# Column sums of four norms by a wide product with ones, the root on the full width, first weights in quarters, six output blocks on GpSimd

## The edit

For norms 1 to 4 the stationary operand of the sum is the full 128 x 128 of ones and `acc` is streamed, so that the sum comes out on every partition for each token; ScalarE takes the root of it from PSUM, and VectorE does the inverse and the Newton step on the full width of tokens; the spread is dropped for these four (norm 0 keeps it). In norm 4 the last three blocks of squares are added by TensorE in PSUM, and the last block is squared by VectorE. The first weight block is loaded and converted in four quarters, the first one by VectorE; the last two pieces of the input are issued by SyncE. Warm-up products go from 15 to 11. GpSimd multiplies six blocks of the first half of the output (scaled beforehand by ScalarE) besides the three of the second. The diff, without declarations of tiles and semaphores and repeated lines:

```diff
 NY_POOL = 3
+NY_DVE = 2
+SQ_PE = 3
 NGT = 4
-WARM_PRODUCTS = 15
+WARM_PRODUCTS = 11
 IDLE_PRODUCTS = 7
 V_BY_VECTOR = {"mv": (1, 3), "gv": (0, 1, 3)}
...
-    out = {11: [("rsum", 3)], 13: [("rspread", 3), ("yout", 0)], 14: [("yout", 1), ("yout", 2)],
-           15: [("yout", n) for n in range(3, 5)]}
+    out = {11: [("rsum", 3)], 13: [("yout", n) for n in range(NY_DVE)]}
     for i in range(4):
-        unit("pgate", i, {n: out.get(2 * i + n, ()) for n in range(2)}, before=(("rspread", 2),) if i == 0 else ())
+        unit("pgate", i, {n: out.get(2 * i + n, ()) for n in range(2)})
...
         unit("pgate", i, {n: out.get(2 * i + 4 + n, ()) for n in range(2)}, before=(("rroot", 3),) if i == 4 else ())
-    sched += [("rsum", 4), ("rspread", 4)]
+    sched += [("rsum", 4), ("rroot", 4)]
...
 MID = {("mq", 1, 0): {4: ("rspread", 0)},
-       ("up", 0, 0): {KT - 1: ("rsum", 1)}, ("up", 0, 1): {4: ("rspread", 1)},
-       ("pgate", 0, 0): {KT: ("rspread", 2)}}
+       ("up", 0, 0): {KT - 1: ("rsum", 1)}}
...
+        sq3 = at("sq3", [P, T], F32, FS + 4800)
+        sqp = [sq2, af, sq3]
...
+        def sums_of(n, j):
+
+            k, (lo, hi) = bank_of[j], SPANS[n - 3] if n >= 3 else (0, T)
+            if n >= 3:
+                return aux[:, k, 0:hi - lo], lo, hi
+            assert bank_of[j + 1] == k + 1
+            return aux[:, k:k + 2, 0:HALF], lo, hi
...
-                    sp.dma_start(wraw[:, 0, 0:UW // 2], ins["w_in"][0, :, 0:UW // 2]).then_inc(raw_first, 16)
-                    sp.dma_start(wraw[:, 0, UW // 2:], ins["w_in"][0, :, UW // 2:]).then_inc(raw_in[0], 16)
+                    for q in range(4):
+                        sp.dma_start(wraw[:, 0, quarter(q)], ins["w_in"][0, :, quarter(q)])\
+                            .then_inc(raw_first[q] if q < 3 else raw_in[0], 16)
+                        if q == 1:
+                            for n in (3, 4):
+                                k0, k1 = X_PIECES[n]
+                                sp.dma_start(xT[:, k0:k1, :], ins["xT"][:, k0:k1, :]).then_inc(x_in[n], 16)
...
-            pool.wait_ge(rs_ready, 5)
-            lo, hi = SPANS[1]
-            for k, (_, n) in enumerate(PLE_ORDER[KT:KT + NY_POOL]):
-                pool.wait_ge(y_pre, k + 1)
+            pool.wait_ge(rs_ready, 4)
+            for g, (a, n) in enumerate(PLE_ORDER[NY_DVE:KT + NY_POOL]):
+                lo, hi = SPANS[a]
+                if a == 0:
+                    pool.wait_ge(y_scaled, g + 1)
+                else:
+                    pool.wait_ge(y_pre, g - (KT - NY_DVE) + 1)
+                    pool.wait_ge(rs_ready, 5)
                 nc.gpsimd.tensor_tensor(yt[:, n, lo:hi], yt[:, n, lo:hi], rsv[:, lo:hi], ALU.mult)\
                     .then_inc(yp_ready, 1)
...
+                j = job_at[("rsum", n)]
+                if n in (1, 2):
+                    for a in range(2):
+                        nc.tensor.matmul(bank(j + a)[:, 0:HALF], ones[:, :], acc[:, a * HALF:(a + 1) * HALF],
+                                         start=True, stop=True).then_inc(aux_ready, 1)
+                    return
+                if n >= 3:
+                    lo, hi = SPANS[n - 3]
+                    b = bank(j)[:, 0:hi - lo]
+                    mm = nc.tensor.matmul(b, ones[:, :], acc[:, lo:hi], start=True, stop=n == 3)
+                    for g in range(2 * KT - SQ_PE, 2 * KT) if n == 4 else ():
+                        if g < 2 * KT - 1:
+                            pe.wait_ge(h3_sq, g + 1)
+                        else:
+                            pe.wait_ge(last_sq, 1)
+                        mm = nc.tensor.matmul(b, ones[:, :], sqp[g % 3][:, lo:hi], start=False, stop=g == 2 * KT - 1)
+                    mm.then_inc(aux_ready, 1)
...
                 for c in chunks_of(n):
...
-                        if c == 0:
-                            pe.wait_ge(h3_sq, 2 * KT)
-                        mm = nc.tensor.matmul(b[0:ln, c:c + 1], sqp[(2 * KT - 1) % 2][:, t0:t0 + ln], ones[:, 0:1],
-                                              start=False, stop=True)
+                    mm = nc.tensor.matmul(b[0:ln, c:c + 1], acc0[:, t0:t0 + ln], ones[:, 0:1], start=True, stop=True)
                 mm.then_inc(aux_ready, 1)
 
             def rspread(n):
 
                 pe.wait_ge(rs_diag, n + 1)
...
-                    mm = nc.tensor.matmul(b[:, 0:full - lo], ones[:, :], d[:, lo:full], start=True, stop=True)
-                    if hi > TP:
-                        mm = nc.tensor.matmul(b[:, TP - lo:hi - lo], ones[0:TS, :], d[0:TS, TP:], start=True, stop=True)
-                    mm.then_inc(aux_ready, 1)
-                    if n == 4:
...
-                    return
+                j, d = job_at[("rspread", n)], sq[:, 1]
                 nc.tensor.matmul(bank(j), ones[:, :], d[:, 0:TP], start=True, stop=True).then_inc(aux_ready, 1)
...
                     if k == 0:
                         pe.wait_ge(hi_first, 1)
-                    elif k == KT // 2:
+                    elif k in (2, 4):
+                        pe.wait_ge(hi_next, k // 2)
+                    elif k == 6:
                         pe.wait_ge(split_hi, 1)
-                        pe.wait_ge(split_lo, 1)
-                    pe.wait_ge(a_hi, k + 1)
-                    pe.wait_ge(a_lo, k + 1)
-                    for n in range(2):
-                        col = (2 * k + n) * P
-                        for x in (ahi, alo):
+                    for x, ready in ((ahi, a_hi), (alo, a_lo)):
+                        pe.wait_ge(ready, k + 1)
+                        for n in range(2):
+                            col = (2 * k + n) * P
                             for a in range(2):
                                 nc.tensor.matmul(ps[:, t + n, a, 0:HALF], whi[:, 0, col:col + P],
                                                  x[:, k, a * HALF:(a + 1) * HALF],
                                                  start=k == 0 and x is ahi, stop=False)
-                    if k == 0:
-                        pe.wait_ge(lo_first, 1)
...
             def rsum(n, j):
 
-                ms, y, t = stat[:, 0, :], rscol[:, :] if n == 0 else stat[:, 1, :], stat[:, 2, :]
-                b = job(j)
...
+                if n:
+                    if n < 3:
+                        rroot(n)
+                    return
...
             def rroot(n):
 
-                ms, y, t = stat[:, 0, :], rscol[:, :] if n == 0 else stat[:, 1, :], stat[:, 2, :]
-                c0, c1 = chunks_of(n)[0], min(chunks_of(n)[-1] + 1, NC)
                 dve.wait_ge(ms_root, n + 1)
+                if n:
+                    j = job_at[("rsum", n)]
+                    x, lo, hi = sums_of(n, j)
+                    y, t = rsv[:, lo:hi], cv[:, lo:hi]
+                    link(V.reciprocal(y, y))
+                    link(V.scalar_tensor_tensor(t, y, -0.5 / D, y, ALU.mult, ALU.mult))
+                    free(V.scalar_tensor_tensor(like(n, t), x, EPS * D, like(n, t), ALU.add, ALU.mult), j)
+                    dve.wait_ge(aux_free[bank_of[j]], use_of[j])
+                    if n < 3:
+                        dve.sem_inc(aux_free[bank_of[j + 1]], 1)
+                    link(V.scalar_tensor_tensor(y, t, 1.5, y, ALU.add, ALU.mult))
+                    dve.sem_inc(rs_ready, 1)
+                    return
+                y, t = rscol[:, :], stat[:, 2, :]
                 link(V.reciprocal(y, y))
                 link(V.scalar_tensor_tensor(t, y, -0.5, y, ALU.mult, ALU.mult))
...
-                if n >= 3:
-                    lo, hi = SPANS[n - 3]
-                    free(V.tensor_copy(out[:, lo:hi], job(j)[:, 0:hi - lo]), j)
-                    dve.wait_ge(aux_free[bank_of[j]], use_of[j])
-                    dve.sem_inc(rs_ready, 1)
-                    return
-                free(V.tensor_copy(out[:, 0:TP], job(j)), j)
-                i = V.tensor_copy(out[:, TP:], job(j + 1)[:, 0:TS])
...
@@ -1305,11 +1345,14 @@
                         lo_half(len(units) - 2, 1)
                     if g >= 1:
                         merge_ple(g - 1)
-                    if g >= 2:
+                    if 2 <= g < 2 * KT - SQ_PE + 2:
                         sum_square(g - 2)
                     if g == 2 * KT - 1:
                         merge_ple(g)
-                        sum_square(g - 1)
+                        dve.wait_ge(h3_new, 2 * KT)
+                        n = PLE_ORDER[g][1]
+                        V.tensor_tensor(sqp[g % 3][:, lo:hi], h3[:, n, lo:hi], h3[:, n, lo:hi], ALU.mult)\
+                            .then_inc(last_sq, 1)
...
-                if g in (KT - 1, 2 * KT - 2):
+                if g in (KT - 1, 2 * KT - SQ_PE - 1):
...
+                    dve.wait_ge(raw_first[0], 16)
+                    V.tensor_copy(whi[:, 0, quarter(0)], wraw[:, 0, quarter(0)]).then_inc(hi_first, 1)
...
                         dve.wait_ge(a_hi, k + 1)
                         V.scalar_tensor_tensor(alo[:, k, :], xT[:, k, :], gains[:, NORM_MIX, k:k + 1],
```

(197 more changed lines are left out.)

## What the kernel has to compute

```python
def rmsnorm(x, g):
    return x * lax.rsqrt(jnp.mean(x * x, axis=-1, keepdims=True) + EPS) * g

a = rmsnorm(h, W['norm_mix_g'][i])                 # norm 0
mix, C, n, m, Sf = token_mixers(a, W, i, ...)      # a @ w_in, then mLSTM and GLA
h = h + mix
c = rmsnorm(h, W['norm_ffn_g'][i])                 # norm 1
f, cv = conv_ffn(c, W, i, cv0[i])                  # c @ w_up, conv, silu, @ w_down
h = h + f
e = rmsnorm(h, W['norm_ple_g'][i])                 # norm 2
h = h + sigmoid(e @ W['w_ple_gate'][i]) * (p[i] @ W['w_ple_proj'][i])
y = rmsnorm(h, W['final_norm_g'])                  # norms 3 and 4: tokens 256 to 575, then 0 to 255
```

## The kernel as it stood

| what | value |
|---|---|
| median of three runs | 1200.26 us |
| the profiled execution's own time | 1199.77 us |
| its span in the profile | 1197.8 us |
| TensorE busy | 1179.2 us (98%) |
| VectorE busy | 739.5 us (62%) |
| ScalarE busy | 371.1 us (31%) |
| GpSimd busy | 2.3 us, 7 instructions |
| mean traffic of the DMA queues | 116 GB/s |

### Its profile

How to read it: one execution, slowest core, us unless ns; L and a number is a source line. 1 busy time by engine, 2 the same in 40 slices (tenths; PEclk the granted TensorE clock), 3 DMA queues, 4 the chain that set the end, 5 groups by cost and what they waited for, 6 DMA issues and landing times.

```text
span 1197.8 us, 21821 instructions
## 1 busy us (share of the span) xinstructions
PE 1179.2 (98%) x9289; PEld 1141.4 (95%) x9289; DVE 739.5 (62%) x1323; ACT 371.1 (31%) x506; POOL 2.3 (0%) x7
## 2 busy tenths in 40 slices
PE   9999999999999999999999999999999999999996
PEld 8999999999999999899999999999999999999995
DVE  6855568665877755564556567676666653323677
ACT  6233332232343322232343223322322321111544
POOL 0000000000000000000000000000000000000000
PEclk9999999999999999999999999999999999999998
DMA  6331332412122266453443441122222133222232
GB/s 217 108 142 71 106 106 89 142 72 91 68 100 104 97 234 233 169 184 130 152 140 124 170 166 71 71 83 94 71 79 99 60 127 129 83 92 93 71 107 79
DMA packets 48768, 138.43 MB, mean 116 GB/s; under 512 B 5364, under 2 KB 24948, under 8 KB 39584
## 3 DMA queue, kind: packets, MB, share of 16 engines
q1 hardware_dynamic: 16296, 89.39, 21.3%
q10 hardware_dynamic: 32376, 47.66, 11.5%
HBM read 113.15 MB, written 23.81 MB: 114 GB/s over the span
## 4 chain that ended last, share of the span: by engine, by line
PE 91%; issue 3%; DVE 3%; ACT 1%; DMA 1%; ACTq 0%; POOL 0%; DVEq 0%; POOLq 0%
PE ps L750 61%; PE ps L756 9%; PE ps L859 6%; PE ps L865 3%; PE ps L777 2%; PE aux L1056 1%; DMA xT<-in_xT 1%; PE aux L1013 1%; PE aux L1066 1%; PE aux L975 1%; PE aux L1003 1%; PE aux L1072 1%; PE aux L969 1%; PE aux L910 0%; ACT whi L1841 0%
## 5 line engine op out<-in xcount | busy, mean ns | idle before, releaser
L750 PE MATMUL ps<-ahi,whi 128*128 128x288 f32 x1536 | 333.4, 299 | 0.2 <-issue 0.2
L750 PE MATMUL ps<-alo,whi 128*128 128x288 f32 x1536 | 330.1, 297 | 0.0
L750 PEld LDWEIGHTS ps<-ahi,whi 128*128 128x128 f32 x1536 | 248.1, 189 | 4.2 <-issue 1.5
L750 PEld LDWEIGHTS ps<-alo,whi 128*128 128x128 f32 x1536 | 247.4, 189 | 0.0
L1117 DVE TENSOR_TENSOR wlo<-wraw,whi 128x2048 fp32r<-128x2048 f32 (+1 forms) x82 | 176.1, 2147 | 79.9 <-ACT whi L1841 75.8
L1841 ACT ACTIVATE whi<-wraw 128x2048 fp32r<-128x2048 f32 (+1 forms) x87 | 156.5, 1799 | 152.3 <-PE ps L750 104.2
L750 PE MATMUL ps<-ahi,wlo 128*128 128x288 f32 x800 | 171.2, 296 | 0.0
L750 PEld LDWEIGHTS ps<-ahi,wlo 128*128 128x128 f32 x800 | 128.8, 189 | 0.0
L756 PE MATMUL ps<-ahi,wlo 128*128 128x288 f32 x736 | 105.6, 296 | 0.0
L756 PEld LDWEIGHTS ps<-ahi,wlo 128*128 128x128 f32 x736 | 100.7, 189 | 0.0
L750 PE MATMUL ps<-aclo,whi 128*128 128x288 f32 x336 | 72.0, 296 | 0.0
(11 more groups left out here) (385 smaller groups left out, 1686.8 us busy)
## 6 DMA issues: line engine op xcount, KB each, us to landing
wraw<-in_w_in SPq DMA_DIRECT2D x31, 1024.0 KB, 5.0
wraw<-in_w_up SPq DMA_DIRECT2D x21, 1024.0 KB, 4.8
gate_scratch<-stg ACTq DMA_DIRECT2D x32, 288.0 KB, 3.2
gt<-gate_scratch ACTq DMA_DIRECT2D x32, 288.0 KB, 3.4
wraw<-in_w_pgate SPq DMA_DIRECT2D x6, 1024.0 KB, 4.8
wraw<-in_w_down SPq DMA_DIRECT2D x8, 704.0 KB, 4.0
wraw<-in_w_down SPq DMA_DIRECT2D x8, 640.0 KB, 3.9
out_C_s<-st ACTq DMA_DIRECT2D x16, 256.0 KB, 2.7
```

The lines of the kernel that those rows point to most:

```text
L750: mm = nc.tensor.matmul(ps[:, t % 2, a, 0:HALF], w, x(k)[:, a * HALF:(a + 1) * HALF], start=f, stop=e)
```

## Measured

The kernel now needs 0.97% more time.

The changed kernel is slower: median 1213.35 us over eight runs, against 1199.59 us for the kernel before in the same session; the ratio over all runs is 1.0097, with a 95% interval of 1.0072 to 1.0121 (the ratio of the two medians alone is 1.0115). Two of the eight runs took 1202.6 us, the others 1212.7 to 1214.1 us; the mean granted clock of those two, 0.988, is that of the others (0.987 to 0.989); four more runs in a later session lay between 1212.5 and 1214.2 us (ratio 1.0113, 1.0097 to 1.0130). The profiled run is one of the many near 1213 us: own time 1213.37 us, span 1211.6 us, 13.8 us longer than the span before.

A forecast was written before the change was run, and what follows sets the result against it. TensorE, 98% busy, was taken to bound the kernel. Start 1.0, second and third norm 2.2 and end 2.8 made 6.0 us off 1200.26, less 0.5 us for hand-overs: 1194.8 us, range 1191.8 to 1197.8.

The forecast's parts named there:

- the price of the root: End of the kernel, after the last root: four passes over 256 columns at 0.41 us each, about as long as the narrow root with its diagonal.
- I expect no new wait in front of TensorE: Second and third norm: VectorE's root becomes four passes over 576 columns but no longer waits for a spread.
- the way to the slow side: Wide roots put 3 us more on VectorE three times, delaying weight splits and slot releases: about 1203 us; slower 0.04.
- The term of the wide sums: Second and third norm: the ten narrow products go, about 1.1 us saved each, 2.2 us together.
- The term of the end: After the last root: spread and copy go, GpSimd starts some 2.5 us earlier; 2.8 us saved with the 0.3 us.
- Six blocks on GpSimd: End: six blocks of the first half on GpSimd and fewer accumulations on VectorE give perhaps 0.3 us.
- The start: First real product, begun at 7.86, should begin 1 to 2 us earlier with a quarter converted by VectorE; 1.0 us counted.
- the right wait: Start: the first column sum waited 0.78 us for VectorE's accumulation, a chain expected to move forward by only about 1 us.

## Afterwards

### Why the prediction was wrong

The main cause of the loss is VectorE's reciprocal on the full width of tokens. It takes 3.75 us for 576 columns, 2.15 us for 320 and 1.75 us for 256, where the column form inverted five columns in 0.19 us. With these four reciprocals replaced by multiplications by 1.0 the changed kernel fell from 1213.35 to 1203.07 us, and with four reciprocals of the same widths added and nothing else the kernel before rose from 1199.22 to 1211.31 us.

- **The step that failed first** was the price of the root: "four passes over 256 columns at 0.41 us each", read off the scaling of output blocks, a multiplication, and applied to a reciprocal. At the norm at the end, which has that width, three of the four passes took 0.42 to 0.43 us and the reciprocal 1.75 us. This alone ate 1.3 us of the 2.8 us counted there. No wide reciprocal stood in the trace of before, only ones of four or five columns at 0.17 to 0.19 us, which say nothing on the cost of a column.
- **"I expect no new wait in front of TensorE"** at the two inner norms failed with it. The reason given was that the root no longer waits for a spread; but on VectorE a pass that TensorE needs stands behind the root and began only when the root had ended. At the norm before the gate TensorE waited 4.7 us for such a pass, the low part of the last feature block, and ran at about half clock for some 4 us after that (granted clock 0.57 from 1135 to 1140). In the FFN it waited 1.2 us for the first tile to be taken out. At the norm of the first half of the output, for which the prediction has no term of its own, it waited 5.3 us in the same way; there VectorE had itself stood idle for 2.91 us ahead of its passes, until ScalarE's root came. The prediction did name this as the way to the slow side, with 3 us more for each of three roots and 1203 us in all, but gave a slower kernel 4 chances in 100.
- **The term of the wide sums** (2.2 us for two norms) had its mechanism right as far as TensorE's products go: the wide products took 1.13 us, and the narrow ones and the spread went. With only the wide sums and the wide root left, the reciprocals replaced, the kernel took 1198.22 us beside 1199.65 us. So this term and the one of the end together were worth 1.4 us where 5.0 had been counted. In that kernel TensorE was busy 5.0 us less than before but idle 3.6 us more, since even with plain passes the full-width root on ScalarE and VectorE made it wait. That the 5.0 us of busy time equal the sum of the two terms is chance: 2.8 us of the sum were counted for the end, where TensorE is busy for only 3.8 of the 13.2 us.
- **The term of the end** (2.8 us) came to nothing. The stretch from the last tile to the end took 13.3 us after and 13.2 us before: the spread went, the reciprocal came, and the five scalings of VectorE took 3.56 us instead of 2.05 us beside GpSimd. GpSimd began its last blocks 1.2 us sooner after the last tile, not 2.5 us, and VectorE's scalings now ended after it. With the reciprocals replaced, the six blocks back on VectorE and the start of before, the stretch took 12.6 us, 0.6 us less than before.
- **Six blocks on GpSimd** were counted as a gain of some 0.3 us together with fewer accumulations. With them put back on VectorE the time fell by 3.5 us. While GpSimd ran, VectorE's additions of two SBUF tiles took about 1 us instead of 0.42 us, in a stretch where TensorE waited for VectorE. ScalarE's scaling of these blocks also put off its root, by 0.45 us in VectorE's wait; the share of each is open.
- **The start** (the first weight block in quarters, two input pieces issued by another engine, fewer warm-up products) was counted as 1.0 us faster and was slower: put alone into the kernel before, it took 1200.78 us beside 1199.22 us. In the changed kernel TensorE began 0.70 us earlier, but the first column sum, which ends that stretch, came 1.2 us later: ScalarE waited 1.61 us for the third quarter, and its squares, from which the sum is made, began at 16.23 us instead of 14.67 us. Which part of the new start puts the chain off most was not separated. The prediction had the right wait in view and moved it the wrong way.

The three costs (10.3, 3.5 and 1.6 us) add up to the loss and the 1.4 us that the rest gains. Not explained are two of the twelve runs of the changed kernel, which took 1202.6 us.

### What to carry to other kernels

Before an operation is moved from a narrow to a wide form, look for a row of that very operation at that width; a reciprocal is not priced by a multiplication, and by these prices it is best taken where the data is narrowest, ahead of the spread. Work taken off the busiest engine is worth its time only if the engine that gets it has room at that place: here VectorE is 62% busy on average, and yet it is what TensorE waited for in all the long waits of the stretches that were changed. And when blocks go to GpSimd, count what they do to VectorE beside it.

### What the runs showed of the hardware

The reciprocal's cost by width, next to a plain pass, from the changed kernel's list of the operations on the tile `rsv` (min, median and max of four in ns; the min is that of 256 columns, the max that of 576):

```profile
L1189 DVE RECIPROCAL rsv<-rsv x4: 1753/2952/3753, 715.3 to 1202.3; 128x576 f32<-128x576 f32 x2, 128x320 f32<-128x320 f32 x1, 128x256 f32<-128x256 f32 x1
L1190 DVE SCALAR_TENSOR_TENSOR cv<-rsv x4: 426/624/757, 719.1 to 1204.1; 128x576 f32<-128x576 f32 x2, 128x320 f32<-128x320 f32 x1, 128x256 f32<-128x256 f32 x1
```

From 256 to 576 columns the reciprocal grows by 2.00 us, 6.25 ns a column, and the plain pass by 0.33 us, 1.03 ns a column: a factor of six. Against a multiplication by a constant, which took 0.29 and 0.46 us for these widths where it replaced the reciprocals, it is a factor of twelve. The Trainium skill, on the page "VectorE: DVE Perf Modes" (section "First, the fixed hardware budget"), says that the reciprocal is an iterative divide with a repeat count of 8. That the reciprocal is several times dearer than passes of the same width fits this; how the repeat count enters the 6.25 ns no run here shows.

GpSimd slowed only some of VectorE's passes. In the changed kernel GpSimd multiplies five output blocks in the 5.70 us from 1184.77. Beside it VectorE's passes with one input in PSUM kept 0.41 to 0.42 us for 256 columns; of those with two SBUF tiles a multiplication took 0.50 us, two additions 0.97 and 1.09 us (0.42 us with the six blocks back on VectorE), and a subtraction of 1024 columns 1.77 us instead of 1.23 us. The five last scalings read the factor from PSUM before the change and from SBUF after it, and went from 2.05 to 3.56 us beside GpSimd. Before, where GpSimd ran beside the last two of them, each took 0.48 us; after, the median is 0.94 us. The Trainium skill, "GPSIMD Engine Reference", section "1. Specifications", says that GpSimd's SBUF interfaces are shared with VectorE and in contention with its instructions that have two SBUF inputs; these passes agree.

Halving the first load did not bring it in sooner: in five profiles with the new start a block of 256 KB could be converted from 6.68 to 7.14 us, and in three with the old start the one of 512 KB from 6.75 to 7.00 us, with the other input loads under way at the same time.
